# Two raw weight slots instead of four, and six halves of split weights instead of four

**Profiler page.** How to read it: one execution, slowest core, us unless ns; L and a number is a source line. 1 busy time by engine, 2 the same in 40 slices (tenths; PEclk the granted TensorE clock), 3 DMA queues, 4 the chain that set the end, 5 groups by cost and what they waited for, 6 DMA issues and landing times.

```text
span 2506.3 us, 29305 instructions
## 1 busy us (share of the span) xinstructions
PE 2493.3 (99%) x11088; PEld 2060.9 (82%) x11088; DVE 1577.5 (63%) x1970; ACT 1214.2 (48%) x1531; POOL 185.9 (7%) x309
## 2 busy tenths in 40 slices
PE   9999999999999999999999999999999999999998
PEld 7888788888888888888888888888888888888887
DVE  7565665665666666675767766776655555555556
ACT  6454444444445453444545556465544444444444
POOL 0010000000010100000001100010100000000000
PEclk9999999999999999999999999999999999999999
DMA  9676666666687877776777754675766666666664
GB/s 330 206 229 212 212 210 204 217 208 199 218 235 227 243 223 230 228 233 210 218 244 243 238 163 152 229 228 192 237 216 210 201 209 218 203 215 204 214 205 146
DMA packets 261740, 542.81 MB, mean 217 GB/s; under 512 B 13440, under 2 KB 19712, under 8 KB 261248
## 3 DMA queue, kind: packets, MB, share of 16 engines
q1 hardware_dynamic: 240992, 477.32, 58.9%
q0 software_dynamic: 20496, 63.98, 9.3%
q10 hardware_dynamic: 144, 0.06, 0.0%
HBM read 507.23 MB, written 34.08 MB: 216 GB/s over the span
## 4 chain that ended last, share of the span: by engine, by line
PE 98%; DVE 1%; DMA 1%; ACT 0%; issue 0%; POOL 0%; ACTq 0%; DVEq 0%
PE job L1998 31%; PE job L1999 31%; PE job L2004 31%; PE group L2022 1%; DMA rqn<-across 0%; PE att L2292 0%; PE att L2043 0%; PE att L2293 0%; PE group L2314 0%; PE att L2188 0%; PE att L2057 0%; PE att L2056 0%; PE att L2053 0%; PE att L2036 0%; DMA across<-rtmp 0%; PE att L2173 0%
## 5 line engine op out<-in xcount | busy, mean ns | idle before, releaser
L1173 DVE TENSOR_TENSOR lo<-raw,hi 128x1024 fp32r<-128x1024 f32 (+1 forms) x880 | 1054.8, 1215 | 665.8 <-ACT hi L671 650.2
L671 ACT ACTIVATE hi<-raw 128x1024 fp32r<-128x1024 f32 (+1 forms) x880 | 921.9, 1055 | 1111.3 <-PE job L2004 1101.9
L1998 PE MATMUL job<-hi,xh 128*128 128x512 f32 (+1 forms) x2272 | 888.0, 391 | 1.9 <-DVE xl L1209 1.6
L1999 PE MATMUL job<-hi,xl 128*128 128x512 f32 (+1 forms) x2272 | 881.5, 388 | 0.0
L2004 PE MATMUL job<-lo,xh 128*128 128x512 f32 (+1 forms) x2272 | 605.1, 388 | 0.0
L1998 PEld LDWEIGHTS job<-hi,xh 128*128 128x128 f32 x2272 | 426.4, 188 | 92.6 <-issue 3.0
L1999 PEld LDWEIGHTS job<-hi,xl 128*128 128x128 f32 x2272 | 426.9, 188 | 88.4 <-issue 2.1
L2004 PEld LDWEIGHTS job<-lo,xh 128*128 128x128 f32 x2272 | 425.6, 188 | 87.5
L1998 PE MATMUL job<-hi,ah 128*128 128x512 f32 x832 | 326.1, 392 | 0.0
L1999 PE MATMUL job<-hi,al 128*128 128x512 f32 x832 | 323.9, 389 | 0.0
L2004 PE MATMUL job<-lo,ah 128*128 128x512 f32 x832 | 222.5, 389 | 0.0
(11 more groups left out here) (330 smaller groups left out, 1215.1 us busy)
## 6 DMA issues: line engine op xcount, KB each, us to landing
raw<-in_ret_w_in SPq DMA_DIRECT2D x95, 1024.0 KB, 5.2
raw<-in_pool_w_in SPq DMA_DIRECT2D x64, 1024.0 KB, 6.2
raw<-in_w_gate SPq DMA_DIRECT2D x44, 1024.0 KB, 5.2
raw<-in_w_up SPq DMA_DIRECT2D x44, 1024.0 KB, 5.1
raw<-in_w_down SPq DMA_DIRECT2D x44, 1024.0 KB, 5.0
raw<-in_ret_w_out SPq DMA_DIRECT2D x32, 1024.0 KB, 5.1
raw<-in_pool_w_out SPq DMA_DIRECT2D x32, 1024.0 KB, 5.3
raw<-in_w_in SPq DMA_DIRECT2D x28, 1024.0 KB, 5.6
```

The costliest lines, as they stand in the source:

```text
L671: act.activation(hi[:, (U.at * 2 + h) % HS, :, 0:n], src, ACT.Copy).then_inc(hi_ready, 1)
L1173: dve.tensor_tensor(lo[:, (U.at * 2 + h) % LS, :, 0:n], src, hi[:, (U.at * 2 + h) % HS, :, 0:n].bitcast(F32), ALU.subtract).then_inc(lo_re ...
L1998: pe.matmul(o, oh[:, kt, ts], w, start=first and k == 0, stop=False)
L1999: pe.matmul(o, ol[:, kt, ts], w, start=False, stop=False)
```

**Timings so far.**

| | before |
|---|---|
| median of 3 runs | 2506.39 us (2505.79 to 2506.41) |
| the profiled execution's own time | 2508.08 us |
| its span | 2506.3 us |
| PE busy | 2493.3 us (99%) |
| DVE busy | 1577.5 us (63%) |
| ACT busy | 1214.2 us (48%) |
| chain that ended last | PE 98%; DVE 1%; DMA 1% |
| granted TensorE clock | 0.999 |
| moved | 542.81 MB, mean 217 GB/s |

**Computes.**

```
h = x + retention(rms_norm(x))            # w_in 2048 x 12288, 8 heads, silu gate, w_out 4096 x 2048
h = h + pooling(rms_norm(h))              # w_in 2048 x 8192, 4 windows, group weights 1024 x 1024, w_out
x = rms_norm(h, final_norm)
x = x + [mla(n), diff_attention(n)] @ w_out      # n = rms_norm(x)
x = x + cross_attention(rms_norm(x), mem)
x = x + (silu(n @ w_gate) * (n @ w_up)) @ w_down # n = rms_norm(x), hidden width 5632
out = rms_norm(x)
```

**Change tried.** The slots of `raw` go from four to two, and the rings `hi` and `lo` from four halves to six each; together they take as many bytes as before. A load thus waits for the low part of the unit two before it, not four before it, and a split waits for the half six before it. The two kept tiles keep their size. The waits of the last two units' splits are written anew, since two of the four last units don't pass through the ring. VectorE's wait for the pooling counts moves from ahead of the pooling stage to the first place where they are read: SyncE issues that transfer in order behind a load that now waits for splits which stand behind the old place of the wait.

```diff
-RAW = 4
-HS = 4
-LS = 4
+RAW = 2
+HS = 6
+LS = 6
...
-        hi_kept, lo_kept = stage(("hi_kept", [P, HS, 2, NB], F32R), ("lo_kept", [P, LS, 2, NB], F32R))
+        hi_kept, lo_kept = stage(("hi_kept", [P, 4, 2, NB], F32R), ("lo_kept", [P, 4, 2, NB], F32R))
...
-            split_hi(Pos(DOWN_U + 2), back=HS + 4)
-            split_hi(Pos(DOWN_U + 3), back=HS + 4)
+            split_hi(Pos(DOWN_U + 2))
+            split_hi(Pos(DOWN_U + 3), back=2 * HS)
...
             def mix(i, c):
...
+                if i == 0 and c == 0:
+                    dve.wait_ge(cnt_in, 16)
...
-            dve.wait_ge(cnt_in, 16)
             for tile in (upad, wsum, wmix):
                 dve.memset(tile[:, :, 0:PAD], 0.0)
...
-            split_lo(Pos(DOWN_U + 2), back=LS + 4)
+            split_lo(Pos(DOWN_U + 2))
             add_half(0, 0)
-            split_lo(Pos(DOWN_U + 3), back=LS + 4)
+            split_lo(Pos(DOWN_U + 3), back=2 * LS)
```

**Effect.** Run time went up by 0.67%.

The changed kernel took 2523.03 us, the median of four runs (2521.4 to 2525.28), against 2506.14 us: the ratio is 1.0067, with a 95% interval from 1.0055 to 1.0078. It is slower by 16.9 us. The prediction was 2507.4 us with a range to 2514.

What follows compares the result with a forecast made beforehand. The prediction took TensorE to bound the kernel everywhere, busy 2493.3 of 2506.3 us. It added a stall of about 1 us at the start to 2506.4 us, giving 2507.4 us, range 2503.5 to 2514.

Steps and rivals of the forecast that it cites:

- What bounds the kernel: Whole kernel: TensorE bounds it, busy 2493.3 of 2506.3 us; deeper rings could win at most 0.22%, all recorded waits gone.
- the 13.0 us of idle time: TensorE's idle time over the kernel, set beside 5.5 us of recorded waits; much of it put to first load and tail.
- the lead of the loads: Steady state: splits run three units ahead; a load has 19 us until its first half must be split, before 25 us.
- The refill: Both raw slots empty: refilling takes about (5.2 + 3.4) / 2 = 4.3 us per unit, under TensorE's 5.7 us.
- Landing time: Weight loads land in 5.2 us, at most 15.0 us; both were said to fit into the 19 us available.
- The start: Kernel start: x and the split of unit five come one to two us later, stalling TensorE about 1 us.
- The other side: Start and stage ends: two slots don't carry the load, stalls of 2 to 3 us at three or four places; 2515 us, 0.16.
- The counts and the tail: Pooling and kernel end: moving the counts' wait frees only VectorE time TensorE doesn't wait for; the tail keeps its order.

**Why the prediction was wrong.**

**The main cause.** The kernel became slower, 2523.0 us against 2506.1, because two raw slots are too few at the starts of stages; the deeper rings can't stand in for them. The time from the issue of a weight unit's load to the moment when TensorE is done with the unit ahead fell from a median of 24.8 us to 14.8, and at the start of the kernel and of the FFN what was left didn't cover even the landing (9.7 us against 10.4 for one load, 12.0 against 12.8 for another). With two slots and the rings left at four halves it took 2521.7 us. With three slots and only the high ring at six it took 2507.3 us, the same as before within the measurement (ratio 0.9996 to 1.0015).

**What bounds the kernel: right.** The prediction said that TensorE bounds it and that deeper rings have almost nothing to win, since only 0.3 us of TensorE's waits ended on a high part of a weight. Nothing of the rings was seen in the times. A slip without weight: the 13.0 us of idle time, which it sets beside 5.5 us of recorded waits, contain them.

**The step that failed: the lead of the loads.** The prediction reckoned that with two slots a load has 19 us until its first half must be split, which is 20.4 us until TensorE wants the unit, because the split runs three units ahead of TensorE. For four slots its reckoning was right: 25 us, and the median was 24.8. With two slots it was 14.8 us, and 14.7 in the FFN's even stretch from 1900 to 2440 us, where nothing stalls. The split began a median of 8.2 us ahead, two units as before (8.1), and about one unit in eight was split three units ahead: ScalarE's splits waited 303 times for a weight to land (918.7 us in all) and 82 times for room in the ring, against 8 and 710 times before. The refill, reckoned at (5.2 + 3.4) / 2 = 4.3 us a unit, had no such reserve: behind the first 60 us, a unit held its slot for 11.2 us in the mean, from the issue of its load to the end of its low split, which with two slots is 5.6 us a unit, TensorE's own pace. One landing in ten took over 7.8 us, and one split in ten, from its start on ScalarE to its end on VectorE, over 6.9. With three slots the median lead was 20.4 us.

The lead is shortest where the split engines have other work in front. A slot is free only when VectorE has made the low part of its unit. Ahead of the FFN VectorE's low splits stand behind drains of TensorE's products, and ScalarE's next split stood behind a wait of 10.3 us for a result of TensorE; three loads in a row left within 0.03 us of the end of such a low split. So the loads of the FFN's weight units 2 and 4 (counted from 0) left only 10.5 and 12.0 us ahead, against 24.5 and 21.3 before. A raw slot is filled without ScalarE and VectorE; a place in the ring is filled only when their programs get to it. The change turned buffer of the first kind into buffer of the second.

**Then the wait moved to another tile.** The prediction looked for stalls on weights. The longest, 5.1 us, was on the low activations of the FFN. VectorE makes them from the high part, which ScalarE makes behind the splits in its program, and ScalarE stood 6.9 us for the weight of the FFN's unit 4 while the activations' data had been there for at least 10 us (landed by 1800.3 us at the latest, used at 1811.0). The table at the head of the page "TensorE: Matmul & The Clock Gate" in the Trainium skill says that ScalarE and VectorE take their queues strictly in order; the trace agrees, with this 6.9 us.

**Landing time: allowed for, but not beside so short a lead.** The prediction took 5.2 us for a landing, at most 15.0, and both fit into 19 us. The load of FFN unit 4 took 12.8 us, behind the 1 MB of the final gain and beside the activations' way through memory; that would have fitted too, but its lead was 12.0 us. With that 1 MB moved away the lead was the same 12.0 us, the landing took 7.0 us, the FFN's loss fell from 8.2 to 0.6 us in the trace, and the time fell to 2515.1 us. With the splits placed one unit earlier instead, the lead was 15.1 us, the landing 8.8 us, and the loss there 1.8 us in the trace; the time, 2518.4 us, doesn't separate that kernel from the change by itself. Neither part makes the loss alone: with four slots the lead was 21.3 us and the landing 9.2, with three 15.3 and 10.1, and the same transfers and the same order cost nothing there.

**The start: right place, too small.** The prediction said that x, whose load stands behind that of the fifth weight unit, would come one to two us later, and with it the next split, which stands behind the square sums of x; TensorE would stall for about 1 us. The last of x landed 4.9 us later, that split came 4.0 us later (37.60 against 33.57 us), and the stall was 2.6 us. ScalarE's waiting for x itself was only 0.7 us, because ScalarE was late too: the fifth unit's load had waited for a split, and its own split came before the square sums. And the weight of the late split landed 5.0 us later than before, at 36.9 us. All three go back to loads that waited for a slot; by these times, taking away one of them alone would have gained at most 0.7 us.

**The clock was left out.** After both large waits of TensorE, 2.6 us at the start and 5.1 us at the FFN, the granted clock was at 1.2 GHz for a few microseconds, which cost 1.6 us each time. The prediction has no term for it.

**The other side was named, with too low a chance.** "Two slots don't carry the load at the start and at stage ends where other transfers stand in the queue" is what happened, at two large places; it was given 2515 us, with 0.16 for all that is slower by over 0.2%. A third and smaller loss, 1.7 us at the keys of the cross attention, isn't settled: with three slots 1.3 us of it stayed.

**The counts and the tail.** The move of the wait for the pooling counts stood in every kernel here and was not tried alone. Behind the start of pooling all of them were 1.4 to 1.9 us better off against the trace of the kernel before, whose 1.6 us wait on `xl` there is gone. The moved wait can't be the reason: in the kernel before TensorE's wait was over at 749.7 us, and the counts' transfer was issued only at 754.6 us. What held `xl` was ScalarE, which makes the high part ahead of it and waited for a transfer of activations (in the kernel before):

```profile
ACT xh L697 <- DMA rqn<-across: 4.9, 1, 4.9
```

The last piece of that transfer took 10.9 us in the kernel before and 4.9 in the change; why is open. The tail cost nothing. Open too is why the other timed runs of the change and of the variants with two slots are some microseconds longer than the profiled ones, while those of the kernel before are shorter than its profiled one (2506.1 against 2508.1 us); the stalls differ from run to run, and only one run of each has a trace.

**What to carry to other kernels.**

Buffers that are filled by an engine whose program also has other waits are not worth as much as buffers that a transfer fills alone. Before moving room from one to the other, look at every place where the filling engine stands for something else, and ask which loads are held then and what else is in the queue; the mean rate and the mean landing time don't show it. A wait that this makes can turn up on another tile, one that is made later in the same engine's program.

**What the runs showed of the hardware.**

Two idle stretches of TensorE, 2.6 us and 5.1 us, had the granted clock at its lower level around them: its mean was 0.66 over the 5 us behind the first, and 0.93 over the 12 us and 0.68 over the 8 us around the second. An idle stretch of 5.9 us in the kernel with two slots and the rings of four did the same (0.61 over the 8 us around its end); one of 2.3 us in the kernel with earlier splits did not. The products behind each of the three took about 1.6 us longer than at the upper level, beside the wait itself, so a short stall can cost more than its own length.

The landing of a 1 MB load took 5.3 us in the median with two slots, and 12.8 us for one that was issued 3.8 us behind another 1 MB transfer on the same queue while GpSimd's transfers of activations ran; with that other transfer moved away, the same load landed in 7.0 us.
